# Expert stage with eight lanes of twelve tiles, a ring of 18 row buffers, indirect stores for the last three lanes, and no kept residual tiles

**Profiler page.** One profiled execution on the slowest core, in us unless ns is written; L12 is line 12 of the kernel. 1 busy time (PEld: TensorE's weight loads), 2 busy tenths in 40 slices (PEclk: granted clock), 3 DMA queues, 4 the chain that ended last, 5 costly groups with the idle time before them and its releaser, 6 DMA issues.

```text
span 2272.2 us, 45124 instructions; the slowest of 8 cores (2240.7 to 2272.2 us)
## 1 busy us (share of the span) xinstructions
PE 1692.2 (74%) x12113; PEld 972.0 (43%) x12113; DVE 1088.9 (48%) x3065; ACT 1142.1 (50%) x2899; POOL 871.3 (38%) x937
## 2 busy tenths in 40 slices
PE   0378888888599999999959999999277888794000
PEld 0244444444255555566526656666133433342000
DVE  3557778787543221111135767776323422233444
ACT  1257777777455667777725555555034434342000
POOL 3357777766500000000012355444444544453442
PEclk9689999999799999999989999999589999997555
DMA  8766556555496445332265699993698778897999
GB/s 201 238 141 133 126 127 131 123 126 113 103 272 185 124 103 131 98 81 61 49 159 111 129 148 166 168 165 85 138 327 297 257 265 272 290 323 252 328 328 330
DMA packets 135984, 409.25 MB, mean 180 GB/s; under 512 B 26423, under 2 KB 51639, under 8 KB 130112
## 3 DMA queue, kind: packets, MB, share of 16 engines
q0 software_dynamic: 57152, 189.87, 38.1%
q1 hardware_dynamic: 69376, 182.95, 26.3%
q10 hardware_dynamic: 9216, 33.56, 3.9%
HBM read 443.49 MB, written 181.93 MB: 275 GB/s over the span
## 4 chain that ended last, share of the span: by engine, by line
PE 54%; DMA 19%; ACT 9%; issue 7%; DVE 4%; POOL 2%; SPq 1%; POOLq 1%; ACTq 1%; DVEq 0%; another core or an unknown queue 0%; PEldq 0%
DMA s_wall<-ewb_all,s_widx 7%; PE bank L632 7%; DMA s_y<-ys_s,s_pos 7%; PE bank L1209 6%; PE bank L1992 5%; PE bank L1583 5%; PE bank L1234 5%; PE bank L1195 4%; PE bank L1196 4%; PE bank L1547 3%; PE bank L1599 2%; PE bank L2007 2%; DMA tab_s<-s_tb_m 2%; ACT s_junkK L786 1%; ACT s_junkQ L778 1%
## 5 line engine op out<-in xcount | busy, mean ns | idle before, releaser
L1246 ACT ACTIVATE s_PTt<-bank,s_rsk 128x512 bf16<-128x512 f32 (+1 forms) x576 | 354.0, 651 | 157.9 <-DVE s_x2t L1295 82.6
L632 PE MATMUL bank<-s_w_all,s_xT 128*128 128x512 bf16 (+1 forms) x1280 | 291.5, 375 | 2.1 <-DVE s_xT L838 1.4
L1992 PE MATMUL bank<-s_wall,s_XsT 128*128 128x512 bf16 x768 | 197.6, 403 | 65.5 <-DMA s_wall<-ewb_all,s_widx 43.5
L1209 PE MATMUL bank<-s_Vaug,s_PTt 128*128 128x129 bf16 x2112 | 222.1, 221 | 25.7 <-ACT s_PTt L1246 24.9
L1209 PEld LDWEIGHTS bank<-s_Vaug,s_PTt 128*128 128x128 bf16 x2112 | 162.3, 98 | 147.9 <-issue 42.4
L1195 PE MATMUL bank<-s_QT,s_KTn 128*128 128x512 bf16 (+1 forms) x576 | 209.2, 363 | 15.0 <-DVE s_KTr L1064 15.0
L1931 POOL DMA_INDIRECT s_wall<-ewb_all,s_widx x96 | 97.9, 1020 | 208.5 <-PE bank L2007 185.7
L632 PEld LDWEIGHTS bank<-s_w_all,s_xT 128*128 128x128 bf16 x1280 | 120.6, 98 | 131.8 <-issue 5.8
L2088 DVE TENSOR_TENSOR s_hid<-bank,s_sa 128x256 bf16<-128x256 f32 x96 | 40.8, 424 | 260.0 <-ACT s_sa L2023 240.3
L2023 ACT ACTIVATE s_sa<-bank 128x256 f32<-128x256 f32 x96 | 36.9, 384 | 224.0 <-PE bank L1992 208.1
L1992 PEld LDWEIGHTS bank<-s_wall,s_XsT 128*128 128x128 bf16 x768 | 71.3, 101 | 156.4 <-issue 95.0
(11 more groups left out here) (339 smaller groups left out, 3887.8 us busy)
## 6 DMA issues: line engine op xcount, KB each, us to landing
ys_s<-s_yt SPq DMA_DIRECT2D x96, 512.0 KB
s_xt<-x SPq DMA_DIRECT2D x32, 512.0 KB
ewb_all<-ew_g POOLq DMA_DIRECT2D x32, 512.0 KB
ewb_all<-ew_u POOLq DMA_DIRECT2D x32, 512.0 KB
ewb_all<-ew_d POOLq DMA_DIRECT2D x32, 512.0 KB
s_x2t<-x SPq DMA_DIRECT2D x32, 512.0 KB, 5.3
x_s<-s_x2t ACTq DMA_DIRECT2D x32, 512.0 KB, 6.6
s_x3t<-x_s SPq DMA_DIRECT2D x32, 512.0 KB, 10.0
```

What stands on the lines that cost most here:

```text
L632: mm = pe.matmul(B[key][:, 0:n], lhsT=xT[b][:, c, :], rhs=w_all[:, c, a:a + n], start=(c == 0), stop=(c == 7))
L1209: mm = pe.matmul(B[key][:, 0:129], lhsT=pt[:, (s - r0) * 128:(s - r0 + 1) * 128], rhs=Vaug[:, j, h, :], start=(j == 0), stop=(j == 4 * i + s))
L1246: act.activation(out=PTt[m % 4][:, 0:n], in_=B[key][:, 0:n], func=AF.Exp, scale=rsk[:, j, h:h + 1]).then_inc(*B.empties(key))
L1992: mm = pe.matmul(B[key][:].rearrange("p (g f) -> p g f", g=2), lhsT=XsT[n % 3][:, c, :], rhs=wgu[:, c, :, :], start=(c == 0), stop=(c == 7))
```

**Old kernel.**

| what | value |
|---|---|
| time, median of 3 runs | 2269.69 us (2264.55 to 2294.84) |
| the profiled execution | 2273.78 us, span of its slowest core (core 1) 2272.2 us |
| PE busy | 1692.2 us, 74% of the span |
| DVE, ACT, POOL busy | 1088.9, 1142.1, 871.3 us |
| DMA | 409.25 MB, mean 180 GB/s |
| expert matmuls of line 1992 | 197.6 us busy, 65.5 us idle before them |

**Task.**

```python
for l in range(DEPTH):
    h = rms_norm(x, attn_norm_g[l])
    proj = h @ w_in[l]
    ...
    x = x + jnp.concatenate([a_out, r_out], axis=-1) @ w_out[l]
    hc = rms_norm(x, cross_norm_g[l])
    m = rms_norm(mem, mem_norm_g[l])
    x = x + memory_cross_attention(hc, m, ...)
    hm = rms_norm(x, moe_norm_g[l])
    x = x + hierarchical_moe(hm, ...)
# hierarchical_moe, per batch row: argmax picks one of 4 groups, top-2 of its 8 experts; gate = g_w * local_w
a = jnp.einsum('sd,edf->sef', hr, w_gate)      # 32 experts, 1024 -> 256
u = jnp.einsum('sd,edf->sef', hr, w_up)
act = jax.nn.silu(a) * u * gate[:, :, None]
return jnp.einsum('sef,efd->sd', act, w_down)  # 256 -> 1024
```

**Modification.** The 96 tiles are cut into eight lanes of 12, so there are eight weight buffers; two of them are allocated outside the stage, and their space later holds the four residual buffers of the last stage. The gathered rows use the eight row buffers and ten others that hold normalized rows before, 18 in all, and run 14 tiles ahead. Results of lanes 0 to 4 leave by a plain store through four buffers; those of lanes 5 to 7 leave by an indirect store on GpSimd's queue through three, with a new index table `yidx` that is out of bounds for padding rows, so these are not written. No residual tile is kept: phase 3 stores all 32 and the last stage reads all 32, in their natural order. The position sums of VectorE are cut in quarters, to use a smaller temporary.

```diff
--- before.py
+++ after.py
@@ -16,7 +16,8 @@
 EPS = 1e-6
 NCST = 649
 SEQ_MAX = 4096
-LANES, LANE_TILES = 6, 16
+LANES, LANE_TILES = 8, 12
+FULL_LANES = 5
 FAR = 1048576.0
 
 
...
@@ -1366,8 +1369,9 @@
 
                 last = run[(NT // 4 - 1) % 2]
                 dve.wait_ge(*placed.all())
-                dve.wait_ge(*iot(1))
+                dve.wait_ge(*iot(2))
                 dve.tensor_copy(out=pidx[:], in_=pidx_i[:]).then_inc(*rt.up())
+                dve.tensor_copy(out=yrow[:], in_=yrow_i[:]).then_inc(*rt.up())
                 dve.tensor_tensor(out=n_e[:], in0=last[:, 4, :], in1=EOFF, op=ALU.subtract).then_inc(*rt.up())
                 after()
                 ts(nt_e[:], n_e[:], 127.0, None, ALU.add, ALU.bypass)
@@ -1417,9 +1421,11 @@
                 after()
                 dve.scalar_tensor_tensor(out=wa[:], in0=bank[:, 3 * NTS:4 * NTS], scalar=-FAR, in1=wa[:], op0=ALU.mult, op1=ALU.add).then_inc(*rt.up())
                 dve.tensor_tensor(out=xa[:], in0=xa[:], in1=xv[:], op=ALU.add).then_inc(*rt.up())
+                dve.tensor_tensor(out=yrow[:], in0=yrow[:], in1=xv[:, Y0:NTS], op=ALU.add).then_inc(*rt.up())
                 after()
                 dve.tensor_copy(out=widx[:], in_=wa[:]).then_inc(*rt.up())
                 dve.tensor_copy(out=xidx[:], in_=xa[:]).then_inc(*B.empties(("tab",)))
+                dve.tensor_copy(out=yidx[:], in_=yrow[:]).then_inc(*rt.up())
                 dve.tensor_tensor(out=ge[:], in0=GL, in1=gm[:].unsqueeze(2).broadcast_to([128, NT, 4]), op=ALU.subtract).then_inc(*exps.up())
                 dve.tensor_tensor(out=ex[:], in0=esel[:], in1=em[:].unsqueeze(2).broadcast_to([128, NT, 8]), op=ALU.subtract).then_inc(*exps.up())
                 dve.tensor_tensor(out=tmp[:], in0=te[:], in1=nt_e[:], op=ALU.subtract).then_inc(*rt.up())
@@ -1450,7 +1456,8 @@
                         return sb(name, shape, dt, stack)
                     return [sb("%s%d" % (name, i), shape, dt, stack) for i in range(n)]
 
-                NX, NS = KEPT, 6
+                NX, NS = 7, 6
+                x1t = p3("x3t", [128, 1024], F32, NX)
                 Vp = p3("Vp", [128, 8, 1024], BF16)
                 mg, mg_t = p3("mg", [128, 1024]), p3("mg_t", [128, 8])
                 w_rt0, w_rt = p3("w_rt0", [128, 8, 36]), p3("w_rt", [128, 8, 36])
@@ -1509,9 +1516,8 @@
                                 sp.dma_start(out=t_[:], in_=src).then_inc(*w_ld.up(16))
                         if alive(r - 2):
                             t = r - 2
-                            if t < NT - KEPT:
-                                sp.wait_ge(*B.empty(("o1", t)))
-                                sp.dma_start(out=out_d[rows(t), :], in_=x1t[t % NX][:]).then_inc(*d_x2[t % NX].up(16))
+                            sp.wait_ge(*B.empty(("o1", t)))
+                            sp.dma_start(out=out_d[rows(t), :], in_=x1t[t % NX][:]).then_inc(*d_x2[t % NX].up(16))
                     for s in d_x2:
                         sp.wait_ge(*s.all())
 
...
@@ -1903,32 +1910,54 @@
                 def p5(name, shape, dt, n):
                     return [sb("%s%d" % (name, i), shape, dt, ps) for i in range(n)]
 
-                NX = NX5
-                wall = p5("wall", [128, 6144], BF16, LANES)
+                rowb = [xrow[i][:] for i in range(NX5)] + hm_b
+                NX = len(rowb)
+                wall = [w01[:, i, :] for i in range(2)] + [w[:] for w in p5("wall", [128, 6144], BF16, LANES - 2)]
                 XsT = p5("XsT", [128, 8, 128], BF16, 3)
                 sa, hid, hidT = p5("sa", [128, 256], F32, 3), p5("hid", [128, 256], BF16, 3), p5("hidT", [128, 2, 128], BF16, 3)
-                yt = p5("yt", [128, 1024], F32, 5)
+                yt, yr = p5("yt", [128, 1024], F32, 4), p5("yr", [128, 1024], F32, 3)
                 t8, gs4 = sb("m_t8", [128, NT, 8], F32, ps), sb("m_gs4", [128, NT, 4], F32, ps)
                 gsum, gnum, a1, a2, den = (sb("m_" + n, [128, NT], F32, ps) for n in ("gsum", "gnum", "a1", "a2", "den"))
-                m32, pd = sb("m_m32", [128, NT, 32], F32, ps), sb("m_pd", [128, 2, NT], F32, ps)
-                d_w, d_x, d_y = sigs.soft("w_in", LANES), sigs.soft("rows_in", NX), sigs.new("y_out", 5)
+                m32 = t8[:].rearrange("p a b -> p (a b)").rearrange("p (t e) -> p t e", e=32)
+                pd = sb("m_pd", [128, 2, NT], F32, ps)
+                d_w, d_x, d_y, d_yr = sigs.soft("w_in", LANES), sigs.soft("rows_in", NX), sigs.new("y_out", 4), sigs.soft("y_rows_out", 3)
                 silu, wt = sigs.new("silu"), sigs.new("weights")
                 order = [(r + d, st) for r in range(-1, NTS + 1) for d, st in ((0, 1), (1, 0), (-1, 3), (0, 2)) if 0 <= r + d < NTS]
                 for n, st in order:
                     for key in ((("x",), ("gu",), ("h",), ("y0", "y1"))[st]):
                         B.use((key, n))
 
+                AHEAD = 14
+
+                def result(n):
+
+
+                    lane, k = n % LANES, n // LANES
+                    if lane < FULL_LANES:
+                        j = FULL_LANES * k + lane
+                        return yt[j % 4], d_y[j % 4], j // 4
+                    j = (LANES - FULL_LANES) * k + lane - FULL_LANES
+                    return yr[j % 3], d_yr[j % 3], j // 3
+
                 def tile(n):
                     return (n % LANES) * LANE_TILES + n // LANES
 
                 def p5_pool():
-                    reg_ew, reg_xs = pool.to_reg(32 * 128 - 1), pool.to_reg(32 * SEQ_MAX - 1)
+                    reg_ew, reg_xs, reg_ys = pool.to_reg(32 * 128 - 1), pool.to_reg(32 * SEQ_MAX - 1), pool.to_reg(NPOS - 1)
+
+                    def store_y(n):
+                        i = tile(n)
+                        y, left, uses = result(n)
+                        pool.wait_ge(*B.empty(("y0", n)))
+                        pool.wait_ge(*B.empty(("y1", n)))
+                        pool.indirect_dma_start(out=ys_d[:, :], out_offset=bass.IndirectOffsetOnAxis(ap=yidx[:, i - Y0:i - Y0 + 1], axis=0),
+                                                in_=y[:].bitcast(I32), in_offset=None, bounds_check=reg_ys, oob_is_err=False).then_inc(*left.up(16))
 
                     def load_w(n):
                         if n >= LANES:
                             pool.wait_ge(*B.full(("y1", n - LANES)))
                         i = tile(n)
-                        pool.indirect_dma_start(out=wall[n % LANES][:], out_offset=None, in_=ewb_all[:, :],
+                        pool.indirect_dma_start(out=wall[n % LANES], out_offset=None, in_=ewb_all[:, :],
                                                 in_offset=bass.IndirectOffsetOnAxis(ap=widx[:, i:i + 1], axis=0),
                                                 bounds_check=reg_ew, oob_is_err=False).then_inc(*d_w[n % LANES].up(16))
 
@@ -1936,13 +1965,13 @@
                         if n >= NX:
                             pool.wait_ge(*B.full(("x", n - NX)))
                         i = tile(n)
-                        pool.indirect_dma_start(out=xrow[n % NX][:].bitcast(I32), out_offset=None, in_=xs_d[:, :],
+                        pool.indirect_dma_start(out=rowb[n % NX].bitcast(I32), out_offset=None, in_=xs_d[:, :],
                                                 in_offset=bass.IndirectOffsetOnAxis(ap=xidx[:, i:i + 1], axis=0),
                                                 bounds_check=reg_xs, oob_is_err=False).then_inc(*d_x[n % NX].up(16))
 
                     for s in d_wb:
                         pool.wait_ge(*s.all())
-                    pool.wait_ge(*xz(NX))
+                    pool.wait_ge(*xz(NX5))
                     load_w(0)
                     for s in d_hm:
                         pool.wait_ge(*s.all())
@@ -1950,20 +1979,30 @@
                     for n in range(1, LANES):
                         load_x(n)
                         load_w(n)
+                    for n in range(LANES, AHEAD):
+                        load_x(n)
                     for n, st in order:
                         if st == 3:
+                            if n + AHEAD < NTS:
+                                load_x(n + AHEAD)
+                            if n and (n - 1) % LANES >= FULL_LANES:
+                                store_y(n - 1)
                             if n + LANES < NTS:
-                                load_x(n + LANES)
                                 load_w(n + LANES)
+                    store_y(NTS - 1)
+                    for s in d_yr:
+                        pool.wait_ge(*s.all())
 
                 def p5_sp():
                     for n, st in order:
-                        if st == 3:
+                        if st == 3 and n % LANES < FULL_LANES:
                             i = tile(n)
+                            y, left, uses = result(n)
                             sp.wait_ge(*B.empty(("y0", n)))
                             sp.wait_ge(*B.empty(("y1", n)))
```

(83 more changed lines are left out.)

**Estimate beforehand.** The prediction took bursts of weight traffic to bound the expert stage, with DMA engines near full in the last stage. It summed 2270 - 30 (expert waits) + 11 (last stage) to 2251 us, range 2228 to 2276.

**Effect.** Change in run time: +1.3%.

The changed kernel takes 2310.42 us as the median of its runs (2294.35 to 2385.68), against 2270.72 us before. The ratio is 1.0126, with a 95% interval of 1.0063 to 1.0188: the kernel is slower by 1.3%, inside the 2% band but clear of noise.

A forecast was written before the change was run, and what follows sets the result against it.

The forecast's parts named there:

- 36 indirect stores cost about 1 us each on GpSimd: Expert stage: 36 added indirect result stores on GpSimd at about 1 us, for which that engine has room.
- The expert stage would gain 30 us from fewer waits for weights: Expert stage: 30 us off TensorE's 43.5 us of weight waits, slow matmuls and two more first-burst loads included.
- Eight lanes would fetch weights early enough to fill the slack: Expert stage: weights come eight tiles ahead, not six, filling stretches where DMA engines are only 0.75 to 0.80 busy.
- 6 MB less to move, worth 19 us: Expert stage: about 10 MB of stores removed, 4 MB of weights added; net 6 MB of 123, about 19 us.
- Each wait for weights would be followed by matmuls at the lower clock: Expert stage: TensorE waits 17 times for weights, 43.5 us, each wait followed by slower-clock matmuls.
- The last stage would lose 11 us: Last stage: without kept residuals it reads seven more 0.5 MB tiles, 3.7 MB at 330 GB/s, plus 11 us.
- The way to the other side: Experts gain only 5 us, GpSimd's stores delay weight loads as much, last stage adds 15: about 2285 us.

**Why the prediction was wrong.**

The prediction was 2251 us, 20 us faster; measured were 2310 us and a ratio of 1.0126. The main cause is the indirect store of the last three lanes on GpSimd's queue. With those results stored by plain stores on SyncE, and all else as in the changed kernel, the counted runs took 2268 to 2283 us against 2294 to 2316 us, and the ratio to the kernel before fell from 1.0126 to 1.0007. With the indirect stores, TensorE's semaphore signals reach ScalarE and VectorE microseconds late on the cores of die 0 (cores 0 to 3), and those cores set the time.

- **The failed step: 36 indirect stores cost about 1 us each on GpSimd, "which has room".** Their issue does cost 1.01 us, and GpSimd was never the limit. But they were priced by the issuing engine's busy time alone. What they cost is a hold-up of other engines' signals, about once a round of eight tiles: 29 to 54 us per core of die 0, beside 4 to 12 us with plain stores. The expert stage of die 0 is 33 us longer for them (427 against 394 us). It is not the dropped rows: with the indirect stores writing every row, signals were late all the same, and the ratio was 1.0193. Nor is it the eight lanes: with six, and two of them stored indirectly, the ratio was 1.0175. Late signals are not new, though: the kernel before had up to 33 us of them on a core of die 0, and 6 to 41 us when only its kept residuals were given up. The indirect stores of results raise die 0's mean to 31 to 57 us in four kernels; the four without them had 2 to 20 us.
- **The expert stage would gain 30 us from fewer waits for weights.** On die 1 (cores 4 to 7), where signals were on time, it gained 20: from 400 to 380 us. On die 0 it lost 17: from 410 to 427 us. On core 1 TensorE's waits for weights, 43.5 us before, are gone from the list, and 56.4 + 24.6 us of ScalarE's waits for late signals stand in their place.
- **Eight lanes would fetch weights early enough to fill the slack.** No run shows that. With plain stores, eight lanes and the ring of row buffers left die 1's expert stage at 398 us against 400 before, and TensorE still waited 29 to 38 us a core for weights there, against 28 to 41 us with six lanes and no kept residuals (14 to 31 us in the profiled execution before, with die 1 at a lower clock). With the padding rows dropped as well these waits fell to 14 to 23 us.
- **6 MB less to move, worth 19 us.** On die 1 the indirect stores shorten the expert stage from 398 us (plain stores, padding written) to 380 us, so dropping padding is worth about 18 us where nothing else is in the way. Eight lanes and the ring alone, with plain stores, bring 9 us as a mean of all cores (405 to 396 us), nearly all of it on die 0.
- **Each wait for weights would be followed by matmuls at the lower clock.** In the trace before, 9 of core 1's 17 such waits were: the eight gate and up matmuls behind them took 2.5 to 3.6 us. Behind the other 8 they took 1.89 us, the full pace. So the 30 us, which include these slow matmuls, counted too many of them.
- **The last stage would lose 11 us.** It lost 10, from 195 to 205 us at nearly the same rate (327 GB/s, 322 before). Giving up the kept residuals in the kernel before, with nothing else changed, cost 17 us in that stage and a ratio of 1.0067. The term was right in kind and near in size.
- **A term that was missing.** The gap between the two stages grew from 5.3 to 11.7 us; with plain stores it is 4.9 us, and in all four kernels with indirect stores it is 12 to 14 us. The last stage's first gather has to wait until the last indirect store has landed. That is 6 to 7 us on every core.
- **The way to the other side** named GpSimd's stores as holding back weight loads, with 5 us for it. The culprit was right and the mechanism was not: the signals between engines were late.

On die 1, with no late signal, the 20 us gained in the expert stage went back in the gap (6 us) and the last stage (11 us), and its cores took 2244.7 us as before (2243.6). So the forecast gain of 20 us fails on die 1 too, where nothing stalled.

The sum on the slowest core: expert stage +25, gap +7, last stage +5, stages ahead of the experts +5, together the 41.5 us between the two profiled spans.

What holds the signals back stays open, and so does whether it is the indirect form of the store or any further transfer on GpSimd's queue. The trace gives one lead. On the cores with late signals some semaphore records are missing: the changed kernel's trace has 20,443 to 20,999 on each core of die 0, 23,398 to 23,423 on each of die 1; and where every row was stored indirectly, cores 4 and 5 had 21,261 and 21,339 and late signals, cores 6 and 7 had 23,428 and 23,438 and none. But records are missing without late signals too: core 1 of the kernel before had 21,463 and not one late signal. The Trainium skill says, in "NOTIFIC — the notification-queue block", section 7.1, that the block's internal pipeline back-pressures rather than lose a record. By that rule the recording itself could hold engines up. Late signals would fit that; the missing records would have to be lost somewhere else, and no run here tests it. Every run here comes with spans and clocks of its cores, so how large the cost is when nothing is recorded was not measured.

**What to carry to other kernels.**

An indirect DMA isn't paid for by the microsecond that GpSimd spends on it: before adding one to a queue that already carries two per tile, look for late signals, and compare the cores of both dies, since the slowest core sets the time. Compare dies at the same granted clock: the 17 us that die 1 seemed to gain here came from a lower clock in the execution before. Price each part of a bundled change on its own: here dropped padding (18 us) was real, but brought a cost of 33 us in the expert stage of die 0 and 7 us at its end, and giving up kept tiles for buffer space took back 10 to 17 us from a stage that runs at the full rate of its transfers. Where the next stage waits for the last store, the plain store was the quicker one to end on (a gap of 5 us against 12 to 14); ending on a plain store alone was not tried.

**What the runs showed of the hardware.**

- TensorE's semaphore signals can arrive 1 to 14 us late in the changed kernel, with the matmuls long ended; four signals of one core that were up to 3.5 us overdue were recorded within 0.18 us of each other. It was nearly always die 0, in the kernel before too (up to 33 us a core). On die 1 it was over 1.3 us in sum only on two cores of the kernel that drops no row.
- An indirect store at the end of a stage held the next one up for longer than a plain store: on core 1 10.5 us passed from the issue of the last indirect store to the first gather. From the start of the last result copy to the first gather it was 12 to 14 us as a mean in the four kernels with indirect stores, and 5 us in the four with plain ones.
- A row that an indirect DMA drops still makes a small packet. On core 1, from 1640 to 2105 us, the changed kernel moved 16,235 packets under 512 bytes and the kernel whose indirect stores drop nothing 14,136.
